# Scores of mixer C and of the indexer as two 128-row products of split operands in a two-layer encoder step

### What does this kernel compute?

```python
def dsa_attend(q, q_idx, w_idx, q_pos, k, v, k_idx, k_pos, t5_d, n_sel):
    dots = jnp.einsum('bqhe,bke->bqhk', q_idx, k_idx, preferred_element_type=jnp.float32) * (D_IDX ** -0.5)
    score = jnp.einsum('bqh,bqhk->bqk', w_idx.astype(jnp.float32) * (H_IDX ** -0.5), jax.nn.relu(dots))
    score = jnp.where(chunk_visible(q_pos, k_pos), score, NEG)
    _, sel = lax.top_k(score, n_sel)
    ...

def softmax_attend(q, k, v, bias, valid, sink=None):
    ...
    s = jnp.einsum('...qhgd,...khd->...hgqk', qg, k, preferred_element_type=jnp.float32)
    s = s.reshape(s.shape[:-4] + (h,) + s.shape[-2:]) * (d ** -0.5) + bias
    s = jnp.where(valid[..., None, :, :], s, NEG)
    ...
```

### Which lines change?

C and the indexer get what A, B and D have. `SPLIT` goes, so `is_split` is true for C's key unit and query unit. `QTC` and `KTC` become `QHC`, `KKC` and `KLC`, the indexer's `QI` and `KI` become a `QI` with high and low halves for each head and `KIH` and `KIL`. A score is two fp32r products of 128 rows: high and low query against the high key (twice, stacked), and against the low key. ACT writes a query chunk in two copies of 64 rows instead of one of 128. DVE gets the low parts: two instructions for a query chunk, two or four for a key chunk, two for the cached keys. PE waits for them (semaphore `low`) before it uses a bank again, and the bank of the cached keys is now released by DVE. `VT` of C moves into the memory of `prob`.

```diff
-SPLIT = "ABD"
...
-    return kind in SPLIT and (n < 3 or n >= 3 * (units - 1))
+    return (n < 3 or n >= 3 * (units - 1))
...
-                    if kind in SPLIT:
-                        pe.matmul(out, M[kind].QH[:, m, qs], M[kind].KK[:, ks, keys], start=True, stop=False)
-                        ql, kl = (M[kind].QH, M[kind].KL[:, keys]) if kind == "D" else (M[kind].QL, M[kind].KK[:, ks, keys])
-                        mm = pe.matmul(out, ql[:, m, qs], kl, start=False, stop=not masked)
-                    else:
-                        mm = pe.matmul(out, M[kind].QT[h, qs], M[kind].KT[h, keys], start=True, stop=True)
+                    pe.matmul(out, M[kind].QH[:, m, qs], M[kind].KK[:, ks, keys], start=True, stop=False)
+                    ql, kl = (M[kind].QH, M[kind].KL[:, keys]) if kind in "CD" else (M[kind].QL, M[kind].KK[:, ks, keys])
+                    mm = pe.matmul(out, ql[:, m, qs], kl, start=False, stop=not masked)
...
                 if n >= 3:
                     pe.wait_ge(S["act_ev"], at("act_ev", n - 2))
+                    pe.wait_ge(S["low"], at("low", n - 2))
                 product(at, n // 3, n, n % 3, rows=HD + 4 if n >= 6 else P)
             pe.wait_ge(S["act_ev"], at("act_ev", 9))
+            pe.wait_ge(S["low"], at("low", 9))
...
-                        mm = pe.matmul(score_bank(h % 2)[0:nq, a:a + w], QI[hs, h // 2, q0:q0 + nq],
-                                       KI[hs, k0 + a:k0 + a + w], start=True, stop=True)
+                        out, q = score_bank(h % 2)[0:nq, a:a + w], QI[:, h, q0:q0 + nq]
+                        pe.matmul(out, q, KIH[:, k0 + a:k0 + a + w], start=True, stop=False)
+                        mm = pe.matmul(out, q, KIL[:, k0 + a:k0 + a + w], start=False, stop=True)
...
-                elif n >= 3 * (proj_part(kind, kv)["units"] - 1):
-                    ins = act.activation(m.QT[:, cs], src, ACT.Copy, scale=HD ** -0.5)
...
-                split_groups = [g for g in range(len(KV_GROUPS[proj])) if KV_GROUPS[proj][g][0] == "cache"] if proj in list(SPLIT) else []
+                split_groups = [g for g in range(len(KV_GROUPS[proj])) if KV_GROUPS[proj][g][0] == "cache"] if proj else []
...
+            def index_key_low(src, col, n):
+
+                for half in range(2):
+                    ins = dve.tensor_tensor(KIL[own[half], col:col + n], src[0:HD], KIH[own[half], col:col + n].bitcast(F32), ALU.subtract)
+                return ins
+
+            for n in range(9):
+                dve.wait_ge(S["act_ev"], at("act_ev", n + 1))
...
+            dve.wait_ge(S["cache_hi"], at("cache_hi", 1))
+            index_key_low(ps[:, T_BANKS[(at.static("tgroups") + 3) % 2], 0:PAST], SEQ, PAST).then_inc(S["t_ev"], 1)
```

More of the change, by code:

```diff
@@ L809, in score @@
                         carry_wait()
-                h = slice(HD * m, HD * m + HD)
-                qs, ks = slice(q0, q0 + nq), 0 if kind == "D" else m
+                qs, ks = slice(q0, q0 + nq), 0 if kind in "CD" else m
                 for a in range(0, nk, 512):
@@ L1090, in projected @@
                 own = [slice(0, HD), slice(HD, P)]
-                if kind in SPLIT and n >= 3 * (proj_part(kind, kv)["units"] - 1):
+                if n >= 3 * (proj_part(kind, kv)["units"] - 1):
                     for a in range(MAPS):
-                        for half in range(2) if kind != "D" else (a,):
+                        for half in range(2) if kind in "AB" else (a,):
                             ins = act.activation(m.QH[own[half], a, cs], src[own[a]], ACT.Copy, scale=HD ** -0.5)
@@ L1099, in projected @@
                         ins = copy_tokens(m.KK[own[0], a, :], src[own[a]], c, new)
[L1100 to L1103, removed]
-                elif n >= 3 * (proj_part(kind, kv)["units"] - 1):
-                    ins = act.activation(m.QT[:, cs], src, ACT.Copy, scale=HD ** -0.5)
-                else:
-                    if kind == "C":
-                        copy_tokens(m.KT[0:HD], src[0:HD], c, new)
-                        copy_tokens(m.KT[HD:P], src[0:HD], c, new)
+                else:
+                    if kind in "CD":
+                        for half in range(2):
+                            copy_tokens(m.KK[own[half], 0, :], src[0:HD], c, new)
                     ins = act.activation(m.VT[:, cs], src, ACT.Copy)
@@ L1305, in _ @@
             new = SEQ + PAST
+            own = [slice(0, HD), slice(HD, P)]
             for n in range(9):
@@ L1310, in _ @@
                 if n < 6:
-                    ins = act.activation(QI[:, n // 3, c * CH:(c + 1) * CH], src, ACT.Copy, scale=HD ** -0.5 * 0.5)
-                else:
-                    copy_tokens(KI[0:HD], src[0:HD], c, new)
-                    copy_tokens(KI[HD:P], src[0:HD], c, new)
+                    for a in range(2):
+                        ins = act.activation(QI[own[a], 2 * (n // 3) + a, c * CH:(c + 1) * CH], src[own[a]], ACT.Copy,
+                                             scale=HD ** -0.5 * 0.5)
+                else:
+                    for half in range(2):
+                        copy_tokens(KIH[own[half]], src[0:HD], c, new)
                     ins = act.activation(IWT[:, c * CH:(c + 1) * CH], src[0:HD + 4], ACT.Copy)
@@ L1500, in key_low @@
                         high, low = M[kind].KK[own[0], a, col:col + n], M[kind].KK[own[1], a, col:col + n]
-                    ins = dve.tensor_tensor(low, src[own[0] if kind == "D" else own[a]], high.bitcast(F32), ALU.subtract)
+                    ins = dve.tensor_tensor(low, src[own[0] if kind in "CD" else own[a]], high.bitcast(F32), ALU.subtract)
                 return ins
@@ L1512, in projected_low @@
                     for a in range(MAPS):
-                        for half in range(2) if kind != "D" else (1 - a,):
-                            low = m.QH[own[half], a, cs] if kind == "D" else m.QL[own[half], a, cs]
+                        for half in range(2) if kind in "AB" else (1 - a,):
+                            low = m.QH[own[half], a, cs] if kind in "CD" else m.QL[own[half], a, cs]
                             ins = dve.scalar_tensor_tensor(out=low, in0=src[own[a]], scalar=HD ** -0.5,
```

62 lines of the change are left out of this document (36 added, 26 removed).

### What does the profiler show before the change?

How to read it: one execution, slowest core, us unless ns; L and a number is a source line. 1 busy time by engine, 2 the same in 40 slices (tenths; PEclk the granted TensorE clock), 3 DMA queues, 4 the chain that set the end, 5 groups by cost and what they waited for, 6 DMA issues and landing times.

```text
span 3531.8 us, 49528 instructions
## 1 busy us (share of the span) xinstructions
PE 3046.5 (86%) x17994; PEld 2812.7 (80%) x18153; DVE 1534.0 (43%) x3688; ACT 920.3 (26%) x2255; POOL 881.4 (25%) x434
## 2 busy tenths in 40 slices
PE   1788889888599999999867776789995999999997
PEld 1777778888499999999754564578875999999995
DVE  1445553444522322332537888843454232233224
ACT  2434444444311011101222232244443101110113
POOL 0122122111333343334131110112104334333330
PEclk6889999999799999999966665699997999999998
DMA  5111111110011111111000000001000111111111
GB/s 120 39 44 43 33 38 40 39 39 25 18 48 42 42 48 48 48 36 53 12 14 17 16 16 22 7 25 30 21 7 30 44 40 53 42 48 37 52 36 49
DMA packets 197965, 128.83 MB, mean 36 GB/s; under 512 B 24434, under 2 KB 180402, under 8 KB 197874
## 3 DMA queue, kind: packets, MB, share of 16 engines
q1 hardware_dynamic: 185104, 121.87, 11.4%
q10 hardware_dynamic: 12770, 5.79, 1.1%
HBM read 110.28 MB, written 17.34 MB: 36 GB/s over the span
## 4 chain that ended last, share of the span: by engine, by line
PE 71%; DVE 13%; issue 6%; ACT 4%; POOL 2%; ACTq 1%; DMA 1%; another core or an unknown queue 1%; SPq 0%; DVEq 0%; POOLq 0%; PEldq 0%
PE ps L742 19%; PE ps L743 19%; PE ps L744 19%; PE ps L854 5%; DVE sel_mask L1385 4%; PE ps L766 2%; DVE Y L1555 2%; PE ps L963 2%; PE ps L969 1%; PE ps L1043 1%; PE ps L817 1%; POOL Xl L711 1%; PE ps L819 1%; ACT xf L1278 1%
## 5 line engine op out<-in xcount | busy, mean ns | idle before, releaser
L742 PE MATMUL ps<-Xh,w_hi 128*128 128x352 f32 (+1 forms) x3024 | 991.4, 328 | 162.4 <-POOL w_lo L633 126.5
L743 PE MATMUL ps<-Xl,w_hi 128*128 128x352 f32 (+1 forms) x3024 | 979.5, 324 | 0.0
L744 PE MATMUL ps<-Xh,w_lo 128*128 128x352 f32 (+1 forms) x3024 | 978.6, 324 | 0.0
L631 POOL TENSOR_TENSOR w_hi<-w_raw,zero 128x1024 fp32r<-128x1024 f32 x186 | 351.2, 1888 | 2250.3 <-PE ps L744 1053.1
L742 PEld LDWEIGHTS ps<-Xh,w_hi 128*128 128x128 f32 (+1 forms) x3024 | 575.1, 190 | 167.8 <-issue 126.7
L743 PEld LDWEIGHTS ps<-Xl,w_hi 128*128 128x128 f32 (+1 forms) x3024 | 575.9, 190 | 0.5
L744 PEld LDWEIGHTS ps<-Xh,w_lo 128*128 128x128 f32 (+1 forms) x3024 | 574.0, 190 | 0.5
L633 POOL TENSOR_TENSOR w_lo<-w_raw,w_hi 128x1024 fp32r<-128x1024 f32 x186 | 449.4, 2416 | 14.6
L1639 DVE TENSOR_TENSOR hid_f<-ps,gate_s 128x352 f32<-128x352 f32 x132 | 69.2, 525 | 827.0 <-PE ps L744 827.0
L1646 DVE TENSOR_TENSOR Y<-ps,Y 128x352 f32<-128x352 f32 x528 | 274.4, 523 | 212.8 <-PE ps L744 212.8
L742 PE MATMUL ps<-Hh,w_hi 128*128 128x352 f32 x1056 | 343.7, 325 | 9.9 <-DVE Hl L1641 9.9
(11 more groups left out here) (224 smaller groups left out, 4019.1 us busy)
## 6 DMA issues: line engine op xcount, KB each, us to landing
w_raw<-in_w_ffn_in_dram SPq DMA_DIRECT2D x176, 256.0 KB, 3.1
w_raw<-in_w_ffn_out_dram SPq DMA_DIRECT2D x88, 256.0 KB, 2.8
w_raw<-in_w_in_even_dram SPq DMA_DIRECT2D x48, 256.0 KB, 3.9
w_raw<-in_w_in_odd_dram SPq DMA_DIRECT2D x26, 256.0 KB, 3.4
x_in<-in_x_prompt_dram SPq DMA_DIRECT2D x8, 512.0 KB, 7.5
w_raw<-in_w_out_even_dram SPq DMA_DIRECT2D x16, 256.0 KB, 2.8
w_raw<-in_w_out_odd_dram SPq DMA_DIRECT2D x16, 256.0 KB, 3.4
out_dram<-Y SPq DMA_DIRECT2D x8, 512.0 KB, 2.9
```

Of the source, the lines that this page charges most:

```text
L631: pool.tensor_tensor(view(WH[w][:, :]), raw, zeros, ALU.add).then_inc(S["w_split"], 1)
L742: pe.matmul(out, wh, hi, start=first, stop=False)
L743: pe.matmul(out, wh, lo, start=False, stop=False)
L744: return pe.matmul(out, wl, hi, start=False, stop=last)
```

### How fast was the old version?

| what | value |
|---|---|
| median of three runs | 3535.76 us (3529.82 to 3542.32) |
| the profiled execution, its time | 3533.64 us |
| its span, first to last instruction | 3531.8 us |
| mean granted TensorE clock | 0.902 |
| busy: PE, DVE, ACT, POOL | 3046.5, 1534.0, 920.3, 881.4 us |
| index scoring | 1834.8 to 1886.4 us |
| stages C0 to C4 | 1886.4 to 2320 us |

### What was expected?

PE's low rate was taken to bound the index scoring and DVE C's attention. Terms -16.7 + 23.4 + 16.2 + 2.9 - 13.5 - 2.0 gave +10.3 us, thus 3546 us, range 3533 to 3557.

### Faster or slower?

Run time stayed within half a per cent, up by 0.37%.

The changed kernel takes 3544.8 us (median of 20 runs; 3537.5 to 3553.8) where the kernel before, in 20 runs, takes 3533.9 (3521.1 to 3543.2). The medians differ by 11.0 us (0.31%), and the ratio of the two sets is 1.0037, 95% interval 1.0027 to 1.0047: slower, by 9.5 to 16.6 us. The forecast was 3546, +10 us. The time is as forecast.

What follows compares the result with a forecast made beforehand.

Steps and rivals of the forecast that it cites:

- C0 and C2: Select parts wait on DVE behind the new low parts: +23.4 us in C0, +16.2 us in C2.
- +-2: Allowance in us for a collision of DVE work with POOL's weight split moving to another place.
- Scoring: Index scoring falls from 51.6 to 32.0 us, DVE-bound; less 2.8 of new set-up, net -16.7 us.
- Rival 1: Clock stays at 0.50 in scoring: +2.4 us there, +1.9 at C0's start, 3550 us in all; chance 0.20.
- Rival 3: ReLU and product don't overlap in the scoring: +9 us, 3555 us in all; chance 0.10.
- Waits: In C's attention, shorter scores cut most of DVE's waits for scores: -13.5 us.
- If the waits in attention vanished altogether: Sign of a wrong forecast: no DVE waits left in C's attention, where about 0.2 us each was expected.
- bound of -18: Outer bound in us of the gain in C's attention, if all DVE waits went.
- tails: Last score of each C attention block, after DVE's last row, gets 0.5 us shorter, four times: -2.0 us.
- C1 and C3: Select waits for two copies and two lows more before the last product's OTlC: +1.47 us each, +2.9 together.
- D1 and DL: Stages outside the change, expected to change by 0 us.
- Rival 2: Clock rises to 2.4 GHz in C's attention: -20 us, 3526 us in all; chance 0.12.

Runs made afterwards that it cites:

- e3: Changed kernel with select parts laid between the low parts in C0 and C2; ratio 0.9938 to the kernel before.
- e6: Changed kernel with the second product of each index score left out; scoring 29.9 us for 31.0.
- e4: e3 plus one select part ahead of the third product's low part in C1 and C3, and cached keys' lows earlier in C0; ratio 0.9948 to the kernel before.
- e5: e3 plus one select part ahead of the third product's low part in C1 and C3; ratio 0.9953 to the kernel before.
- e8: Changed kernel with the second product of C's attention score left out; attentions of C1 to C4 47.0, 48.6, 49.1, 57.6 us.
- e11: The kernel of e5 run again, beside that of e3 on one chip; ratio 0.9924 to the kernel before, median 3508.6 us.
- e2: Kernel before with only C split and the indexer left with fp32 scores; ratio 1.0080 to the kernel before.
- e9: Kernel before with index heads 1 and 3 read from the same 64 rows as heads 0 and 2; scoring 63.4 us for 49.4.

### Why was the prediction right, point by point?

**C0 and C2, right, and shown.** C0's select parts were to begin 24.9 us later and began 25.1 later. e3 took 28.6 us out of C0 and C2 by the order alone, though PE then waited longer for the low parts of the products (9.4 us from C0 to C4, for 0.8), which closes the rival that PE's waits are the cause. The term was 2.2 too high, since the second collision of C0's select parts with a weight split moved into C1's attention. This was named as +-2, and its other half makes attention come out 1.9 lower in gain. C2's term was 2.4 too high. Of this 2.0 go with the clock: the last query copy began 32.35 us after the first product before (2110.05 - 2077.7) and 31.29 after (2113.99 - 2082.7), and the sums took 13.5 for 14.4. The granted clock was 0.81 and 0.85 from 2095 to 2105 before, and 1.00 from 2091 to 2114 after; within the sums it was 0.75 from 2140 to 2145 before, and 1.00 from 2160 on after. I had taken the stage's length as fixed.

**Scoring, right.** DVE-bound as forecast, 31.0 against 32.0 less the 1.7 ahead of DVE's first instruction, 30.3; e6 confirms the bound. Rival 1 did not occur in the profile after: the clock rose to 1.00 once the tiles grew, and stayed there. But it came in part in e4, e5, e8 and e11, four of the nine profiles with this scoring. There the clock rose for good 12.2 to 12.4 us after DVE's first sum, for 9.0 to 9.3 in the other five, and the scoring took 31.9 to 32.2 us for 30.9 to 31.0. It fell to 0.50 again near the scoring's end (e5, e8, e11) or 0.8 us into C0 (e4), and stayed there until 4 us into C0. The same scoring can thus go either way, and the changed kernel has one profile only; with its order of C0 the slow start costs 1.8 more (e8). e2 and e6 show its second price (1.6 and 1.5 in C0 for 1.9), and e6 that a scoring at 0.50 is not by itself longer when PE has half the columns. Rival 3 is out by the DVE row above, where three sums of 1024 keys follow in 3.93 us without a gap.

**Attention, right sum, two terms mis-sized.** Waits: -13.5 was forecast, and all 18 us of waits for scores went, of which 15 came off the stages (13.1, and the 2 of the moved collision); where the other 3 went I have not traced. "If the waits in attention vanished altogether" was one of my own signs of being wrong, and it came: I had expected waits of about 0.2 to stay. So this term was 1.6 too small, near the bound of -18 that I had left to the side. But the tails (-2.0) gave nothing. PE at the end of C2's attention, before and then after:

```profile
2073.04 1.94 PE L854 MATMUL ps<-v_tmC,probTC 128*128 128x64 f32 x8 [0.17 <-ACT probTC L1149]
...
2077.71 0.64 PE L742 MATMUL ps<-Xh,w_hi 128*128 128x352 f32 x1
```

```profile
2078.03 1.94 PE L843 MATMUL ps<-v_tmC,probTC 128*128 128x64 f32 x8 [1.29 <-ACT probTC L1133]
...
2082.70 0.64 PE L735 MATMUL ps<-Xh,w_hi 128*128 128x352 f32 x1
```

The score of 160 columns got shorter, and PE then waited 1.29 us for ACT instead of 0.17. ACT's exponentials set this end: from the first of them (2071.04 before, 2076.03 after) to the next product it is 6.67 us both times. I had costed an edit on an engine that had slack, without naming what is late next. e8 shows the same: with half the product the blocks of C2, C3 and C4 are no shorter. A block lost 3.6 to 3.8 us (C1 1.9, with the collision in it), against 3.9 by the sum.

**C1 and C3.** +2.2 and -0.4 for +1.5 each. C1 is 46.0 to 46.6 in five further profiles with the changed order (44.6 in e8) and 43.4 to 44.0 in three with the old one, so its term was 0.7 to 1.0 too small. C3 is 39.1 to 40.4 against 39.5, so its term is nearer to 0.5 than to 1.5. **D1 and DL** came out +2.6 and I had 0. The code there is the same; kernels with unchanged C have 104.1, 104.8 and 106.6 there. An effect of the change can't be told from this scatter. Without it the changed stages sum to +7.5.

**Rival 2** did not come: C's attention stayed at 0.50 to 0.57.

**Slips in the working.** None moves the sum by more than 0.2 us. The step of 0.293 us is 352 times 0.83 ns and not a quotient; 19.6 less 2.8 is 16.8; 28 hand-offs of 0.09 are 2.5; 16 times 0.79 is 12.6. At 1911.27 DVE had 2.6 of C0's six select parts left and not over half. And a lone index head of 1024 keys takes 3.41 us (e9), not four times the 1.22 of a C score's two records, so the pair's overlap is 28% and not the half that the rows seemed to show; the prediction went by the pair's 4.89 and is not touched.

What stays open is the last few us: stage sums give +7.5 to +10, the interval of the times 9.5 to 16.6. The profiled pair does not show the rest. The clock that falls in some executions would add some 3 us to the changed kernel and nothing to the kernel before (1.1 in the scoring and 1.8 in C0, as in e8). This would fit, but one profile of the changed kernel can't show how often it happens.

### What carries over to other kernels?

A new dependent step in an in-order queue costs what stands behind it, not what it takes: 13 us of low parts cost 35 us in two stages, and ready work laid between them got most back. Before counting a gain on one engine, name what is late next: at the end of C's attention it was ACT's chain, and the shorter score gained nothing. Read small effects from stage lengths between fixed places in the trace, which here repeat within 2 us or so, when the total scatters by more.

### What did the runs show of the hardware?

Two fp32 products of 64 rows in different row halves took 4.89 us a pair of 1024 columns at the 1.2 GHz level, and 6.83 in the same half. A head that runs alone takes 3.41.

With half of PE's products in the scoring (e6) the granted clock stayed at 0.50, where it had risen to 1.00 with all of them. The scoring was no longer for it (29.9 us for 31.0), and the stage behind it took 1.5 us more. With all of them the clock fell back near the end of the scoring in e5, e8 and e11, and in C0's first 4 us in e4, and not in the five others. In e8 PE had been busy 1.2 of 2 us in the stretch before it fell; in the changed kernel it was busy 0.7 of the scoring's last 2.8 us, and the clock stayed at 1.00.

While POOL split a weight, small DVE instructions of 0.16 or 0.17 us took up to 1.37 (128x2) and 2.28 us (128x7).
